# Paired weight units stored as one DRAM region per partition instead of one block per transfer

**Trace summary.** The page is one execution under the profiler, slowest core; times in us unless marked ns, Lnnn a source line. Parts: engine busy times, 40 slices in busy tenths (PEclk is TensorE's granted clock), DMA queues, the critical chain, the costliest instruction groups (busy, mean ns, idle before and its releaser), DMA issues.

```text
span 881.6 us, 11694 instructions; the slowest of 8 cores (879.4 to 881.6 us)
## 1 busy us (share of the span) xinstructions
PE 733.6 (83%) x4241; PEld 313.2 (36%) x4241; DVE 179.0 (20%) x494; ACT 92.8 (11%) x234; POOL 7.1 (1%) x28
## 2 busy tenths in 40 slices
PE   3999999999999988777776996887787877667897
PEld 2356555553333344322222342222132322010565
DVE  0340243233101110021112312222222222000001
ACT  4010023110111000020001110000000000000000
POOL 2000000000000000000000000000000000000000
PEclk9999999999999999989997999889989888565999
DMA  8999999999999999999999999999999999999996
GB/s 266 344 351 343 340 345 339 343 342 348 346 346 345 343 336 348 349 345 345 348 336 345 345 350 342 346 345 337 346 349 346 336 346 336 344 347 339 316 333 214
DMA packets 26587, 297.73 MB, mean 338 GB/s; under 512 B 4759, under 2 KB 5340, under 8 KB 5732
## 3 DMA queue, kind: packets, MB, share of 16 engines
q1 hardware_dynamic: 25808, 295.85, 97.5%
q10 hardware_dynamic: 724, 1.14, 0.5%
HBM read 296.70 MB, written 0.26 MB: 337 GB/s over the span
## 4 chain that ended last, share of the span: by engine, by line
DMA 55%; PE 40%; DVE 2%; issue 1%; SPq 1%; ACT 1%; DVEq 0%; ACTq 0%
DMA raw<-w_pairs 40%; PE ps_acc L1017 23%; DMA raw<-w_singles 12%; PE ps_fold L1079 3%; PE ps_x L1207 3%; PE ps_x L1180 2%; PE ps_x L1031 2%; DMA x_tok<-x_token 1%; PE ps_x L1028 1%; DMA raw<-w_last 1%; PE ps_x L1095 1%; PE ps_x L1053 1%; SPq L447 1%; PE ps_x L1272 0%; PE ps_x L1274 0%
## 5 line engine op out<-in xcount | busy, mean ns | idle before, releaser
L1017 PE MATMUL ps_acc<-raw,op_x 128*34 128x512 f32 x704 | 182.2, 657 | 52.2 <-DMA raw<-w_pairs 48.6
L1017 PE MATMUL ps_acc<-raw,xn 128*34 128x512 f32 x576 | 136.1, 605 | 5.1 <-DMA raw<-w_pairs 4.1
L767 DVE COPY folded_in<-ps_acc 34x512 f32<-34x512 f32 (+2 forms) x59 | 39.9, 676 | 359.4 <-PE ps_acc L1017 260.9
L1017 PEld LDWEIGHTS ps_acc<-raw,op_x 128*34 128x34 f32 x704 | 43.0, 119 | 160.8 <-issue 159.8
L1014 PE MATMUL ps_acc<-raw,g_op 128*32 128x512 f32 x264 | 52.6, 872 | 28.3 <-DMA raw<-w_singles 23.0
L565 ACT COPY folded_in<-ps_acc 34x512 f32<-34x512 f32 (+2 forms) x59 | 33.3, 565 | 381.4 <-PE ps_acc L1017 282.1
L1079 PEld LDWEIGHTS ps_fold<-fold_two,folded_in 128*128 128x128 f32 x416 | 55.2, 206 | 50.3 <-issue 50.1
L1017 PE MATMUL ps_acc<-raw,op_b 128*34 128x512 f32 x256 | 63.0, 631 | 10.9 <-DMA raw<-w_pairs 10.9
L1079 PE MATMUL ps_fold<-fold_two,folded_in 128*128 128x34 f32 x416 | 60.9, 294 | 1.3 <-DVE folded_in L767 1.3
L1017 PEld LDWEIGHTS ps_acc<-raw,xn 128*34 128x34 f32 x576 | 31.0, 113 | 75.5 <-issue 74.4
L1017 PE MATMUL ps_acc<-raw,op_a 128*34 128x512 f32 x128 | 30.9, 624 | 13.7 <-DMA raw<-w_pairs 7.2
(11 more groups left out here) (235 smaller groups left out, 457.1 us busy)
## 6 DMA issues: line engine op xcount, KB each, us to landing
raw<-w_pairs SPq DMA_DIRECT2D x238, 1024.0 KB, 26.5
raw<-w_singles SPq DMA_DIRECT2D x40, 1024.0 KB, 12.2
x_tok<-x_token SPq DMA_DIRECT2D x2, 1024.0 KB, 10.3
raw<-w_last SPq DMA_DIRECT2D x1, 1152.0 KB, 9.7
raw<-w_last SPq DMA_DIRECT2D x2, 384.0 KB, 7.6
x_last<-x_token ACTq DMA_DIRECT2D x1, 512.0 KB, 11.0
params<-params ACTq DMA_DIRECT2D x1, 265.0 KB, 13.7
w_gate_in<-w_gate ACTq DMA_DIRECT2D x1, 128.0 KB, 17.3
```

The source lines that it names most:

```text
L767: nc.vector.tensor_copy(folded_in[64:64 + r, n % 2, 0:width], ps_acc[n % 2][64:64 + r, 0:width]).then_inc(evac_down, 1)
L1017: last = nc.tensor.matmul(acc[64 * half:64 * half + NQ, :], operand[name][:, k, :], w_k, start=(k < 2), stop=(k >= KT - 2))
```

**Timings so far.**

| | before |
|---|---|
| time, median of 3 runs | 883.79 us |
| profiled execution: time (8 cores) | 879.4 to 881.6 us spans |
| span of the profiled core, core 5 | 881.6 us |
| PE busy | 733.6 us (83%) |
| DVE busy | 179.0 us (20%) |
| ACT busy | 92.8 us (11%) |
| DMA moved | 297.73 MB, mean 338 GB/s |
| HBM read over the span | 296.70 MB |
| weight queue, share of 16 engines | 97.5% |
| clock, medians of the dies | 0.913 and 0.925 |

**Task.**

```python
def hybrid_layer(h, w_in, b_in, mh_norm, sinks, w_a, w_b, w_out, ...):
    xn = rmsnorm(h, g_pre_mix)
    z = xn @ w_in + b_in
    mq, mk, mv, mi, mf, mo, aq, ak, av, ga, gb = split_sections(z)
    hm = mlstm_chunkwise(mq, mk, mv, mi, log_sigmoid(mf))
    ya = normed(hm) * sigmoid(mo)
    yb = swa_sink_attention(aq, ak, av, sinks)
    y = (sigmoid(ga) * (ya @ w_a) + sigmoid(gb) * (yb @ w_b)) @ w_out
    h = h + rmsnorm(y, g_post_mix)
    return h + rmsnorm(conv_ffn(rmsnorm(h, g_pre_ffn), w_up, conv_w, conv_b, w_down), g_post_ffn)
```

**Patch.**

`w_pairs` was laid out `[pair, parity, partition, 2 units]`, so that each transfer read one contiguous 1 MB. It becomes `[parity, partition, all pairs]`: each partition has its own region with all its 238 pieces of 8 KB end to end (1,949,696 bytes) and 4,096 bytes of padding behind them. A transfer now reads 64 pieces of 16 KB that lie 1,953,792 bytes apart. Number, size, order, destination and waits of the transfers stay the same.

```diff
+REGION_GAP = 1024
...
     pairs = stream[2:SINGLE_FROM].reshape(SINGLE_FROM // 2 - 1, 2, P, UNIT)
-    pairs = pairs.reshape(-1, 2, P // 2, 2, UNIT).transpose(0, 3, 2, 1, 4)
+    pairs = pairs.reshape(-1, 2, P // 2, 2, UNIT).transpose(3, 2, 0, 1, 4).reshape(2, P // 2, -1)
+    pairs = np.pad(pairs, ((0, 0), (0, 0), (0, REGION_GAP)))
...
-    w_pairs, w_singles = given("w_pairs", SINGLE_FROM // 2 - 1, 2, P // 2, 2, UNIT), given("w_singles", N - SINGLE_FROM, P, UNIT)
+    w_pairs, w_singles = given("w_pairs", 2, P // 2, (SINGLE_FROM - 2) * UNIT + REGION_GAP), given("w_singles", N - SINGLE_FROM, P, UNIT)
...
+                at = (2 * pair - 2) * UNIT
                 for parity in range(2):
-                    sp.dma_start(raw[parity:P:2, slot:slot + 2, :], w_pairs[pair - 1, parity]).then_inc(pair_full[pair % PAIRS], 16)
+                    source = w_pairs[parity, :, at:at + 2 * UNIT].rearrange("p (s c) -> p s c", s=2)
+                    sp.dma_start(raw[parity:P:2, slot:slot + 2, :], source).then_inc(pair_full[pair % PAIRS], 16)
```

**Predicted.** The prediction took the weight stream to bound the kernel: 249.6 MB at 344.5 GB/s are 724 us of the span. A rate change of some tenths of a per cent, about 1 us, gave 882.5 us, range 872 to 897 us.

**After the run.** Run time stayed within half a per cent, up by 0.21%.

| | before | after |
|---|---|---|
| time, median of 15 runs | 883.37 us | 885.24 us |
| ratio | | 1.0021, 95% interval 1.0013 to 1.0028 |
| spans of the profiled execution | 879.4 to 881.6 us | 880.7 to 883.3 us |
| profiled core (slowest) | core 5 | core 4 |

The change costs about 1.9 us. In some executions, whatever the kernel, the cores of one die show a lower clock and the time is some per cent longer (one of the 15 after, 925.51 us): the ratios, and the medians given for the experiments, are taken without them. A ratio is estimated from all remaining runs of both kernels and isn't the quotient of two medians.

The account below looks back on a forecast made before the run.

Parts of the forecast that it names:

- What bounds the kernel: Weight stream: 16 DMA engines busy at share 1.00, 344 to 345 GB/s; transfers always queue, only the read rate can change.
- Issue time: Weight transfers: 26.5 us from issue to landing, so they always queue and no issue cost or single latency shows.
- The ceiling: Weight stream: rate already even from stage to stage, looking like a ceiling shared by all readers, not an address fault.
- the sign of the rate's term: Paired weight reads: rate expected to move by some tenths of a per cent, about 1 us, giving 882.5 us.
- the prediction's own rule: Gain in stream rate: TensorE is nearly full from 100 to 300 us; only the 450 us behind pay, 4.5 us per cent.
- The chances: Whole kernel: faster by over 0.2% 0.36, within 0.2% 0.31, slower by over 0.2% 0.33.
- The prediction's price of 7.2 us for one per cent of rate: Paired weights: 249.6 MB at 344.5 GB/s take 724 us, so one per cent of rate is 7.2 us.
- a loss would be paid nearly whole: Weight stream: a lower read rate would lengthen the kernel by nearly all its cost, 7.2 us per cent.
- The strongest way to the other side: Paired weight reads: one contiguous megabyte is friendliest; pieces in 64 distant places cost 1.5% of rate, 11 us, giving 895 us.
- The way to a larger gain: Paired weight reads: neighbouring pieces now collide, an odd multiple of 4 KB spreads them; 2% more rate, 9 us, giving 875 us.

**Why the prediction named the right quantity and the wrong sign.**

**The main cause.** The weight stream bounds the kernel, and its read rate fell by about 0.3% when a transfer's 64 pieces of 16 KB no longer lay in one contiguous run of memory. In windows of 430 us it is 343 GB/s on seven cores and 342 on one, where all eight had 344. By the records of the packets, 225 MB of the stream took 656.1 to 656.7 us on the eight cores, where they had taken 654.0 to 654.8. Over all 249.6 MB of the pairs 0.3% is about 2.1 us; the kernel got slower by 1.9 us (883.37 to 885.24 us, ratio 1.0021, interval 1.0013 to 1.0028).

That the layout of the pieces carries the loss is shown by six further kernels that differ in nothing else. Five of them stand in this table with the change, each beside the runs of the kernel before that were taken with it:

| the 64 pieces of a transfer | us (before) | ratio, 95% | median span of the cores against before, us | 225 MB, us |
|---|---|---|---|---|
| one run, all moved by 4 KB | 882.4 (882.0) | 1.0010, 1.0000 to 1.0019 | +0.6, 0.4 to 0.9 | 653.9 to 654.9 |
| one run, even and odd partitions in two distant regions | 882.9 (882.4) | 1.0009, 0.9991 to 1.0026 | +0.9, 0.6 to 1.2 | 654.7 to 655.7 |
| 32 KB apart | 883.4 (882.0) | 1.0019, 1.0009 to 1.0029 | +1.2, 0.9 to 1.6 | 654.3 to 655.5 |
| 1,949,696 bytes apart (no padding) | 884.6 (882.4) | 1.0025, 1.0007 to 1.0043 | +1.4, 1.1 to 1.7 | 654.8 to 656.4 |
| 1,953,792 bytes apart (the change) | 885.2 (883.4) | 1.0021, 1.0013 to 1.0028 | not on record | 656.1 to 656.7 |
| 20 KB apart | 885.9 (882.4) | 1.0035, 1.0023 to 1.0046 | +3.7, 3.5 to 4.0 | 656.0 to 657.6 |

The sixth, with the pieces exactly 2 MiB apart, took 1542 to 1615 us. The fourth and the fifth column are estimates worked out from the records of the runs; the last comes from one profiled run of each kernel. Separate pieces cost more than one run that was moved, on each chip: 32 KB apart against moved by 4 KB, 0.6 us (0.2 to 1.0); 1,949,696 bytes apart against two regions, 0.5 us (0.1 to 0.9); 20 KB apart against two regions, 2.9 us (2.5 to 3.2). But by the median spans the kernels whose transfers stay one run aren't at zero either, so a part of the loss comes with any move of the blocks.

**What bounds the kernel: right.** The prediction said that the 16 DMA engines are always busy, that transfers always queue, and that only a change of rate could show. The DMA share stayed 1.00 in the stage of the pairs, and the longer time of the stream gives the whole measured difference. Issue time, which the prediction left out because transfers queue, isn't in step with the layouts: the median of the instruction is 566 to 590 ns on the cores of the kernel before and 562 to 592 ns on those of the kernel after.

**The ceiling: possible, with a wrong conclusion.** The prediction took the even rate for a ceiling shared by all readers. The Trainium skill, "HBM Reference", section "Specifications (TRN2)", gives a pair of cores 716 GB/s, about 358 for each; the trace agrees as far as it can, with 344 GB/s on every one of eight cores that read at once, 96% of that share. No run here had fewer cores reading, so that the ceiling is a shared one isn't shown. A ceiling nearly reached leaves more room below than above. The prediction saw this for the way in which TensorE would use a gain, but not for the rate itself.

**The step that failed: the sign of the rate's term.** "I expect it to move by some tenths of a per cent. That gives 724 / 344.5 x 0.5, about 1 us, and 882.5 us": that arithmetic stands for half a GB/s more, and nothing in the rows argued for more rather than less. The rate moved by about 1 GB/s, twice as much, the other way, and the stream took 2.0 us longer in place of 1 us less. The sum has two slips besides. 1 us off the 883.79 us before is 882.7 and not 882.5; and by the prediction's own rule a gain is paid only over the last 450 of the 724 us, which makes it 0.65 us and 883.1. The chances show how little the sign rested on: 0.36 for faster by over 0.2%, 0.33 for slower by over 0.2%, and the outcome lies at the edge of the latter.

The prediction's price of 7.2 us for one per cent of rate holds: 0.3% gives 2.1 us. It also said that a loss would be paid nearly whole, and it was: 2.0 us more over 225 MB, 1.9 us more of the kernel. Its rule for a gain wasn't tested, as no layout was faster.

**The strongest way to the other side: right in kind, too large in size.** It was that one contiguous megabyte is the friendliest pattern, and that separate pieces cost 1.5% of the rate, for 895 us. The measured loss is 0.3%. And "64 distant places" was the wrong reason: with the pieces only 20 KB apart the kernel took 885.9 us beside 882.4, no less than with 1.95 MB.

**The way to a larger gain: no sign of it.** It supposed that neighbouring pieces collide when 16 engines read them in step and that an odd multiple of 4 KB spreads them. Contiguous blocks were the fastest layout of all. Another pitch is ruinous: with the pieces exactly 2 MiB apart the kernel took 1542 to 1615 us, at 168 to 187 GB/s. The Trainium skill, "DMA: Bandwidth & Descriptors", section "Latency and other measured facts", says of copies between HBM tensors that a row pitch of 2 MiB gives 164 GB/s and one of 4 or 8 MiB 103, where 214 is the full rate, that 4 KiB of padding restored it at 4 MiB, and that laying tiles out contiguously is the other cure. The loss at 2 MiB agrees in kind and was larger here, about half of the rate in place of a quarter. At 1.95 MB there was no such collapse to cure: with no padding the kernel took 884.6 us beside 882.4, and the 4 KB of the change bought nothing that could be measured.

**What stays open.** Why a run is read faster than separate pieces, in the memory or on the way to it, isn't shown by these runs, and neither is why a moved or split run costs its 0.6 to 0.9 us. The 20 KB pitch is clearly dearer than that of 1,949,696 bytes (2.4 us by the median span, 2.0 to 2.7), so something beside the separation matters. In the two layouts in which three of four separate pieces begin off a multiple of 16 KB (20 KB apart, and the change) the 225 MB took 656.0 us or more on every core; in the two in which all begin on one (32 KB and 1,949,696 bytes apart) they took 654.3 to 656.4. No experiment moved separate pieces off such a multiple and left the rest alone, so this rival isn't settled. In the 2 MiB kernel the granted clock was lower too (0.75 to 0.78 over the cores of the profiled run), with TensorE idle for 42% of the span of the slowest; the clock's share of the time wasn't taken apart.

**What to carry to other kernels.**

When a stream of large transfers already fills the DMA engines on all cores, multiply its bytes by the change of rate, and ask of a new layout only what it does to the rate. There, give each transfer one contiguous run: with 16 KB pieces, any separation cost 0.19 to 0.35% here, and one run that was moved or split about 0.1%. Keep pieces that are read together from lying 2 MiB apart, which made the kernel 1.75 times as long or more, and look at the GB/s and not at the DMA busy share to see it. To judge a change of some tenths of a per cent, compare the same core before and after, or all cores: the slowest core of one run against the slowest of another mixes in what tells the cores apart.

**What the runs showed of the hardware that was not expected.**

- Pieces of 16 KB cost little at pitches from 20 KB to 1.95 MB (0.19 to 0.35%), but at 2 MiB, 7% more than 1.95 MB, the rate halved (344 to between 168 and 187 GB/s over the cores). A pitch of 32 KB, a power of two as well, cost 0.19%.
- The DMA busy share was 1.00 both at 344 and at 177 GB/s.
- At the 2 MiB pitch cores 0 and 1, 2 and 3, 4 and 5, 6 and 7 ended within 4 us of each other in each of six runs, while these couples lay up to 101 us apart.
- TensorE's waits for the stream go with its own clock more than with the stream: in the kernel before they were 57.9 us on a core at 0.904 and 70.7 us on one at 0.924, at the same 344 GB/s.
